# A one-layer hybrid decoder step on eight cores: weights loaded as contiguous pairs of blocks, constants packed, and a new order of work on all five engines

**Profiler page.** How to read it: one execution, slowest core, us unless ns; L and a number is a source line. 1 busy time by engine, 2 the same in 40 slices (tenths; PEclk the granted TensorE clock), 3 DMA queues, 4 the chain that set the end, 5 groups by cost and what they waited for, 6 DMA issues and landing times.

```text
span 369.2 us, 7838 instructions; the slowest of 8 cores (359.1 to 369.2 us)
## 1 busy us (share of the span) xinstructions
PE 326.2 (88%) x2794; PEld 232.8 (63%) x2794; DVE 270.2 (73%) x599; ACT 267.4 (72%) x521; POOL 222.7 (60%) x194
## 2 busy tenths in 40 slices
PE   1495998797699999999979999999999999999981
PEld 0374895544467877487736966686748775846840
DVE  0438877986867997689945997785577956897773
ACT  3359988676557997679855887587956995885842
POOL 6233461551678269825864479734976698648694
PEclk9999799999899999999989999999999999999998
DMA  7999999999663636272453434353016020350305
GB/s 202 308 321 294 262 236 316 249 254 214 163 196 112 160 128 213 88 194 77 104 183 123 143 88 164 114 202 116 3 57 229 29 87 0 116 173 0 115 28 199
DMA packets 37189, 57.76 MB, mean 156 GB/s; under 512 B 2848, under 2 KB 20128, under 8 KB 37152
## 3 DMA queue, kind: packets, MB, share of 16 engines
q1 hardware_dynamic: 37152, 57.28, 51.4%
HBM read 43.37 MB, written 13.89 MB: 155 GB/s over the span
## 4 chain that ended last, share of the span: by engine, by line
PE 44%; DVE 19%; DMA 16%; ACT 8%; issue 5%; SPq 4%; POOL 2%; POOLq 0%; DVEq 0%; ACTq 0%
PE bank L330 18%; PE bank L468 10%; PE bank L352 9%; DMA xin<-xp 5%; SPq L1120 4%; DMA idf<-c_idf 3%; DMA Spb<-smask 3%; DVE bb L776 2%; DMA xin<-xs 2%; DMA s0buf<-s 2%; DVE rcol L779 2%; DVE s0buf L880 2%; DVE Sst L861 2%; PE bank L315 1%; DVE t1all L910 1%
## 5 line engine op out<-in xcount | busy, mean ns | idle before, releaser
L330 PE MATMUL bank<-hT,w_in_sb 128*128 128x256 bf16 x1280 | 155.3, 278 | 4.7 <-DVE w_in_sb L749 3.7
L330 PEld LDWEIGHTS bank<-hT,w_in_sb 128*128 128x128 bf16 x1280 | 125.3, 100 | 23.8 <-issue 4.0
L352 PE MATMUL bank<-w_in_sb,hT 128*128 128x512 bf16 x256 | 60.5, 386 | 5.2 <-DVE w_in_sb L749 3.3
L468 PE MATMUL bank<-w_out_sb,mixT 128*128 128x512 bf16 x272 | 62.8, 379 | 1.6 <-DVE mixT L924 1.1
L1079 POOL TENSOR_TENSOR xres<-xres,gf_bc 128x1024 f32<-128x1024 f32 (+1 forms) x17 | 46.2, 2715 | 8.7 <-ACT xres L691 8.7
L1065 POOL TENSOR_TENSOR rso<-rso,mhalf 128x4 f32<-128x4 f32 x17 | 20.4, 1200 | 49.5 <-DVE rso L887 49.4
L352 PEld LDWEIGHTS bank<-w_in_sb,hT 128*128 128x128 bf16 x256 | 24.7, 99 | 33.5 <-issue 5.3
L468 PEld LDWEIGHTS bank<-w_out_sb,mixT 128*128 128x128 bf16 x272 | 25.9, 98 | 30.4 <-POOL mixT L1103 2.2
L932 DVE TENSOR_TENSOR xres<-bank,xres 128x512 f32<-128x512 f32 x34 | 23.2, 686 | 9.5 <-PE bank L468 9.4
L691 ACT ACTIVATE xres<-xres,rsf 128x1024 f32<-128x1024 f32 (+1 forms) x17 | 18.6, 1096 | 13.2 <-POOL rsf L1071 13.2
L679 ACT ACTIVATE mixT<-xres 128x1024 bf16<-128x1024 f32 x15 | 15.8, 1054 | 16.1 <-DVE xres L932 16.1
(11 more groups left out here) (189 smaller groups left out, 688.9 us busy)
## 6 DMA issues: line engine op xcount, KB each, us to landing
xin<-xp SPq DMA_DIRECT2D x16, 512.0 KB, 6.8
xres<-xp SPq DMA_DIRECT2D x16, 512.0 KB, 5.6
yp<-xres SPq DMA_DIRECT2D x14, 512.0 KB, 3.0
xres<-w_in SPq DMA_DIRECT2D x20, 256.0 KB, 8.6
s0buf<-s SPq DMA_DIRECT2D x16, 256.0 KB, 3.7
ss_o<-s0buf SPq DMA_DIRECT2D x16, 256.0 KB, 3.7
mixT<-w_in SPq DMA_DIRECT2D x8, 256.0 KB, 8.0
s0buf<-w_in SPq DMA_DIRECT2D x5, 256.0 KB, 8.1
```

What stands on the lines that cost most here:

```text
L330: mm = w.on(e.matmul(banks[bk][:, bl * 256:(bl + 1) * 256], w_in_sb[:, c, col:col + 128], hT[r % 2][:, c, :], start=(c == 0), stop=(c == 7 ...
L352: mm = w.on(e.matmul(banks[bk][:], src[:, c, :], w_in_sb[:, c, 512 * g:512 * g + 512], start=(c == 0), stop=(c == 7)), *room(bk))
L468: mm = w.on(e.matmul(banks[bk][:], mixT[yo(i) % 2][:, c, :], w_out_sb[:, c, 512 * hf:512 * hf + 512], start=(c == 0), stop=(c == 7)), g_mi ...
```

**Timings so far.**

- time, median of 3 runs: 368.91 us (368.86 to 369.57)
- the profiled execution: 370.72 us, span of its slowest core 369.2 us (cores 359.1 to 369.2)
- TensorE busy: 326.2 us (88%)
- VectorE / ScalarE / GpSimd busy: 270.2 / 267.4 / 222.7 us
- mean granted TensorE clock of core 3: 0.978
- DMA: 57.76 MB in 37,189 packets, mean 156 GB/s, 51.4% of the span of 16 engines

**Reference program.**

```python
def _mixer_layer(x, s0, lb, norm_g, w_in, hgrn_norm_g, sgu_ln_g, sgu_ln_b, w_s, b_s, w_out):
    h = _rms_norm(x, norm_g)
    proj = jnp.einsum('bld,de->ble', h, w_in)            # 1024 x 3584
    q, f, i, z_a, u, v, z_b = jnp.split(proj, splits, axis=-1)   # 512 columns each
    qf = silu(q); forget = lbr + (1.0 - lbr) * sigmoid(f)
    o_a, s_new = _hgrn2_chunked(qf, log(forget), 1.0 - forget, i, s0)
    o_a = _rms_norm(o_a, hgrn_norm_g) * silu(z_a)
    v_n = _layer_norm(gelu(v), sgu_ln_g, sgu_ln_b)
    o_b = gelu(u) * _chunk_spatial_mix(v_n, w_s, b_s) * silu(z_b)
    out = x + jnp.einsum('ble,ed->bld', concat([o_a, o_b]), w_out)   # 1024 x 1024
    return out, s_new, v_n[:, L - n_open:]
# run on x_prompt (8, 2048, 1024) with zero state and on x_sample (128, 8, 1024)
# with state_hgrn (1, 128, 4, 128, 128); then y = rms_norm(out, final_norm_g)
```

**Patch.** The host lays the weights out as 36 contiguous arrays of 128 x 1024, each a pair of blocks side by side, so that one transfer brings two blocks in rows of 4096 bytes where two transfers brought rows of 2048 bytes out of rows of 14336 or 4096. Six staging slots of 4096 bytes a partition take the place of twelve of 2048; a slot is free when both its blocks are cast. Spatial weights, their mask, the identity and the score mask become one transfer (`pack`), the three gains one, the two bias halves one. The sample states are stored row-wise, in rows of 2048 bytes where they were 512. The arithmetic is the same; the written order of tasks is new on every engine.

```diff
-    s0 = din("s0", [16, 4, 128, 128])
-    w_in = din("w_in", [D, DIN])
-    w_out = din("w_out", [D, D])
+    s0 = din("s0", [16, 128, 512])
+    wts = din("wts", [36, 128, 1024])
...
-    spat_d = din("spat", [128, 1024])
-    smask_d = din("smask", [128, 256])
+    pack_d = din("pack", [128, 1664])
...
-    ln_g = din("ln_g", [512])
-    ln_b = din("ln_b", [512])
-    fin_g = din("fin_g", [D])
-    c_idf = din("c_idf", [128, 128])
-    c_mask = din("c_mask", [128, 1024], U8)
+    gains_d = din("gains", [2048])
...
+        slots = [xres[0][:], xres[1][:]] + [stage[:, 1024 * k:1024 * k + 1024] for k in range(4)]
+        NSLOT = len(slots)
+
+        def wst(k):
+            return slots[k // 2 % NSLOT][:, 512 * (k % 2):512 * (k % 2) + 512]
...
             def weights(gi):
-                for c in range(8):
-                    k = 8 * gi + c
-                    if k >= NSLOT:
-                        w.wait_ge(*cast_of(k - NSLOT))
...
+                for pair in range(4 * gi, 4 * gi + 4):
+                    if pair >= NSLOT:
+                        on_act, on_dve = casts_of(pair - NSLOT)
+                        w.wait_ge(a_cast, on_act)
+                        w.wait_ge(v_cast, on_dve)
+                    ld(slots[pair % NSLOT], wts[pair], d_w[pair % NSLOT])
...
-            xl(0), xl(1), par_in(), weights(0), xl(SI), xl(2), weights(1), xl(3), weights(2), weights(3), mask_in(), weights(4), weights(5)
-            prep_in(), weights(6), bias_in(), weights(7), weights(8), const_in(), xl(4), s0l(0), vst(SI), xr(0), s0l(1), xl(5), s0l(2), s0x(1, 0)
-            xr(1), s0x(1, 1), s0x(1, 2), st(0), s0x(1, 3)
+            xl(0), par_in(), xl(1), weights(0), xl(SI), weights(1), xl(2), xl(3), weights(2), weights(3), prep_in(), bias_in(), weights(4)
+            weights(5), weights(6), weights(7), weights(8), const_in(), xl(4), s0l(0), vst(SI), s0l(1), s0l(2), xr(0), xl(5), xr(1), s0x(1, 0)
+            s0x(1, 1), s0x(1, 2), st(0), s0x(1, 3)
...
TensorE, first two rounds and one middle round:
-            xT(0), xT(1), F(0, 0), xT(SI), F(0, 1), FS(), QS(), Q(0, 0), xT(2), Q(0, 1), xT(3), ZAS(), F(1, 0), Q(1, 0), ZA(0, 0), F(1, 1), Q(1, 1)
-            ZB(0, 0), scores_sample(), ZBS(), U(0, 0), ZA(0, 1), V(0), ZB(0, 1), V(1), U(0, 1), US(), V(SI), scores(0), I(0), prepare(0), scores(1)
...
+            xT(0), xT(1), F(0, 0), xT(SI), F(0, 1), FS(), xT(2), Q(0, 0), Q(0, 1), QS(), xT(3), ZA(0, 0), F(1, 0), ZAS(), Q(1, 0), F(1, 1)
+            ZA(0, 1), ZBS(), ZB(0, 0), ZB(0, 1), Q(1, 1), US(), scores_sample(), U(0, 0), V(0), scores(0), V(1), U(0, 1), scores(1), I(0)
...
-                mix(s), o_turn(r), F(r, 0), scores(a), F(r, 1), scores(b), o_u(a), state(r, 0), ZA(r, 0), onT(s), mix(a), Q(r, 0), Q(r, 1)
-                out(s, 0), out(s, 1), onT(a), ZB(r, 0), o_u(b), mix(b), state(r, 1), ZA(r, 1), out(a, 0), out(a, 1), state(r, 2), ZB(r, 1), onT(b)
-                U(r, 0), U(r, 1), xT(n0), V(c), V(d), state(r, 3), I(c), out(b, 0), xT(n1), out(b, 1), I(d)
+                o_turn(r), mix(s), F(r, 0), scores(a), state(r, 0), F(r, 1), scores(b), o_u(a), Q(r, 0), mix(a), ZB(r, 0), ZA(r, 0), onT(s)
+                Q(r, 1), out(s, 0), onT(a), o_u(b), out(s, 1), ZA(r, 1), state(r, 1), out(a, 0), out(a, 1), I(c), mix(b), state(r, 2), ZB(r, 1)
+                U(r, 0), V(c), xT(n0), U(r, 1), onT(b), V(d), state(r, 3), out(b, 0), xT(n1), out(b, 1), I(d)
```

More of the change, by code:

```diff
@@ L132, in build_nc, with staged @@
         xin = sbn(2, "xin", [128, D])
-        xres = sbn(3, "xres", [128, D])
+        pack = sb("pack_sb", [128, 1664])
+        xres = sbn(2, "xres", [128, D]) + [pack[:, 0:1024]]
+        stage = sb("stage", [128, 4096])
+        def staged(k, pat="p (h t) -> p h t", **n):
+            return stage[:, 512 * k:512 * k + 512].bitcast(BF16).rearrange(pat, **n)
         xn = sb("xn", [128, D], BF16)
@@ L142, in build_nc @@
         dcolS = sb("dcolS", [128, 4, 16])
[L143 to L147, removed]
+        Qt, Kt, Kh, sza, gu = ([sb(n + "0", [128, 4, 256], BF16), staged(k, h=4)] for k, n in enumerate(("Qt", "Kt", "Kh", "sza", "gu")))
         szb = sb("szb", [128, 4, 256], BF16)
@@ L160, in build_nc @@
         Sst = sb("Sst", [128, 512])
-        Spb = sbn(2, "Spb", [128, 512], BF16)
+        Spb = [pack[:, 1024:1280].bitcast(BF16), sb("Spb1", [128, 512], BF16)]
         on = sbn(2, "on", [128, 512], BF16)
@@ L164, in build_nc @@
         rso = sbn(2, "rso", [128, 4])
-        mixT = sbn(2, "mixT", [128, 8, 128], BF16)
+        mixT = [staged(5 + k, "p (c t) -> p c t", c=8) for k in range(2)]
         t1all = sb("t1all", [128, 1024], BF16)
@@ L172, in build_nc @@
         rsf = sbn(2, "rsf", [128, 1])
-        idf = sb("idf", [128, 128])
-        mask = sb("mask", [128, 1024], U8)
+        idf = pack[:, 1280:1408]
+        mask = pack[:, 1408:1664].bitcast(U8)
         maskP, maskS = mask[:, 0:512], mask[:, 512:1024]
@@ L183, in build_nc @@
         lncol = sb("lncol", [128, 4, 4])
-        gf_bc = sb("gf_bc", [128, D])
-        g_bc = sb("g_bc", [128, 512])
-        b_bc = sb("b_bc", [128, 512])
+        gains = sb("gains_sb", [128, 2048])
+        gf_bc, g_bc, b_bc = gains[:, 0:1024], gains[:, 1024:1536], gains[:, 1536:2048]
         one_sq = sb("one_sq", [128, 128], BF16)
@@ L189, in build_nc @@
         WbdTb = sb("WbdTb", [128, 512], BF16)
-        C_P = sb("C_P", [128, 512])
-        C_S = sb("C_S", [128, 512])
-        s0buf = sbn(3, "s0buf", [128, 512])
+        C_PS = sb("C_PS", [128, 1024])
+        C_P, C_S = C_PS[:, 0:512], C_PS[:, 512:1024]
+        s0buf = sbn(2, "s0buf", [128, 512]) + [stage[:, 3584:4096]]
         s0b = sbn(2, "s0b", [128, 512], BF16)
@@ L225, in build_nc, with casts_of @@
         ACT_ALL, DVE_ALL = 27, 45
[L227 to L237, removed]
+        def casts_of(pair):
+            gi, j = divmod(pair, 4)
+            return 3 * gi + j, 5 * gi + j + 2
+        d_par, d_prep, d_bias, d_const, d_vp, d_vs, d_sp = (sem(n) for n in ("d_par", "d_prep", "d_bias", "d_const", "d_vp", "d_vs", "d_sp"))
         d_xin = [sem("d_xin%d" % k) for k in range(2)]
@@ L432, in o_turn @@
                 w.wait_ge(a_oq, 16)
-                w.wait_ge(d_const, 64)
+                w.wait_ge(d_prep, 16)
                 for h in range(4):
@@ L513, in tensor @@
+            ZA(0, 1), ZBS(), ZB(0, 0), ZB(0, 1), Q(1, 1), US(), scores_sample(), U(0, 0), V(0), scores(0), V(1), U(0, 1), scores(1), I(0)
+            prepare(0), V(SI), o_u(0), I(1), I(SI), prepare(1), V(2), I(2), mix(0), I(3), V(3), ZA(1, 0), onT(0), ZA(1, 1), mix(1), o_u(1)
+            state(1, 0), ZB(1, 0), ZB(1, 1), state(1, 1), out(0, 0), xT(4), out(0, 1), onT(1), state(1, 2), U(1, 0), U(1, 1), state(1, 3)
+            out(1, 0), xT(5), out(1, 1)
             for r in range(2, NR - 1):
                 (a, b), (c, d), (n0, n1), s = TILES[r - 1], TILES[r], following(r), SI if r == SQ else None
-                mix(s), o_turn(r), F(r, 0), scores(a), F(r, 1), scores(b), o_u(a), state(r, 0), ZA(r, 0), onT(s), mix(a), Q(r, 0), Q(r, 1)
@@ L522, in scalar @@
+            scores(12), F(7, 0), scores(13), F(7, 1), mix(12), o_u(12), Q(7, 0), Q(7, 1), onT(12), mix(13), o_u(13), out(12, 0), I(14), out(12, 1)
+            V(14), V(15), I(15), onT(13), U(7, 0), out(13, 0), out(13, 1), scores(14), U(7, 1), scores(15), o_u(14), ZB(7, 0), ZB(7, 1), ZA(7, 0)
+            mix(14), o_u(15), ZA(7, 1), mix(15), onT(14), out(14, 0), onT(15), out(14, 1), out(15, 0), out(15, 1)
         def scalar(e):
@@ L694, in bounds @@
                 w.on(e.activation(lncol[:, :, 1], lncol[:, :, 0], AF.Tanh, scale=0.5), v_lb, 1).then_inc(a_lb, 1)
[L696 to L701, removed]
+            bounds(), xsq(0), xsq(1), cast(0, 0), cast(0, 1), xsq(SI), F(0, 0), cast(1, 0), cast(1, 1), F(0, 1), xsq(2), FS(), ln(0), lnS()
+            cast(2, 0), xsq(3), cast(2, 1), Q(0, 0), cast(3, 0), QS(), Q(0, 1), ZA(0, 0), exps(0), cast(3, 1), F(1, 0), expsS(), ZAS(), cast(4, 0)
+            Q(1, 0), ZA(0, 1), F(1, 1), cast(4, 1), ZBS(), ln(1), ZB(0, 0), cast(5, 0), ZB(0, 1), cast(5, 1), cast(6, 0), Q(1, 1), gvv(0), US()
+            U(0, 0), cast(6, 1), gvv(1), U(0, 1), cast(7, 0), vh(0), cast(7, 1), gvv(SI), osq(0), vh(1), exps(1), vh(SI), cast(8, 0), cast(8, 1)
+            gvv(2), s0c(1, 0), xsq(4), gvv(3), ZA(1, 0), oq(1, 0), ZA(1, 1), osq(1), s0c(1, 1), s0c(1, 2), ZB(1, 0), oq(1, 1), vh(2), ZB(1, 1)
+            xsq(5), oq(1, 2), s0c(1, 3), fsq(0), U(1, 0), U(1, 1), vh(3), oq(1, 3), fsc(0)
             for r in range(2, NR - 1):
@@ L704, in scalar @@
                 (n0, n1), s = following(r), SI if r == SQ else None
[L705 to L710, removed]
+                s0c(r, 0), fsq(z), oq(r, 0), s0c(r, 1), osq(s), F(r, 0), osq(a), F(r, 1), ln(r), Q(r, 0), ZB(r, 0), Q(r, 1), osq(b), ZA(r, 0)
+                fsc(z), fsq(s), ZA(r, 1), s0c(r, 2), oq(r, 1), exps(r), xsq(n0), fsq(a), oq(r, 2), ZB(r, 1), s0c(r, 3), gvv(c), U(r, 0), xsq(n1)
```

(86 more changed lines are left out.)

47 lines of the change are left out of this document (10 added, 37 removed).

**Forecast.** Transfers bound the first 100 us, then TensorE to about 350 us, then a 19 us chain. Savings of 5 us (waits), 1 us (clock) and 1 us (middle order), with state rows and tail 0, gave minus 7: 362 us, range 353 to 369.5.

**After the run.** The edit cost 1.7% of the run time.

The changed kernel took 375.2 us (median of 4 runs, 373.77 to 376.1) against 368.88 us (median of 4, 368.56 to 369.57) for the kernel before. The ratio is 1.0167, with a 95% interval of 1.0133 to 1.02. All times are medians of executions in which no die fell into its slower clock state, and a ratio is estimated from such executions with its 95% interval, so it can differ a little from the quotient of two medians.

A forecast was written before the change was run, and what follows sets the result against it.

The forecast's parts named there:

- The new middle order: 1 us saved: Middle rounds: the new order saves little, 1 us, since TensorE stands still there for only about 5 us in 250.
- The way to the other side: Shared memory sets the transfer rate, and the middle order adds 1 us per round, five times: 373 us; slower given 0.17.
- The weights end 6 us earlier, 5 us of waits return: Head: weights end some 6 us earlier; half of 10.6 us of waits hanging on transfers returns, 5 us.
- the 6 us that I had counted here with the clock: Head: 5 us of returned waits plus 1 us because fuller TensorE work should hold the granted clock.
- Longer rows lift the rate by a tenth: Weight transfers in the head: longer, contiguous rows raise the DMA rate from 293 GB/s by a tenth, a guess.
- State rows: 0: Sample states: replacing the shorter state rows saves DMA time where DMA binds nothing, so 0 us.
- The tail keeps its chain: 0: Last 19 us, a chain with 9.6 us of TensorE idle: it stays, so 0 us saved.

**Why the prediction was wrong.**

The prediction said 362 us, faster by 7 us; the kernel took 375.2 us, slower by 6.3 us, which is also beyond the range of 353 to 369.5 us.

**The main cause, which the prediction did not have.** At the end of each of rounds 2 to 6 the new order issues VectorE's last layer-norm task of a tile, one element per partition, just after GpSimd has begun a multiply of 2.35 us. The task is held until the multiply ends and shows 2.25 us instead of 0.15; the same task of the tile before it is held in the same way, for 0.97 to 1.92 us. In rounds 3 and 4 ScalarE waits for the task and TensorE 1.84 us for ScalarE; in rounds 5 and 6 and behind the loop TensorE waits 1.14 to 2.40 us for VectorE itself. On the slowest core the held tasks make up 12.8 us of the chain that ended last. Behind ten of the sixteen waits for ScalarE the granted clock fell as well: on core 5 to 0.68 and 0.62 for 5 us. Round 4 went from 37.6 us to 39.1 on the two cores where the clock held and to 40.6 or 40.7 on the six where it fell. Three runs show the cause. With the GpSimd multiply cut to 8 of 1024 columns and every order kept, the kernel took 361.0 us, and round 4 37.0 us; the same cut in the kernel before changed nothing (ratio 1.0003). With the small tasks moved ahead of GpSimd's long ones, and all work done, it took 362.5 us. With the old order in the loop alone it took 362.5 us. The kernel before took 366.9 us beside these runs.

**"The new middle order: 1 us saved".** This is the step that failed. I argued that TensorE stood still for only about 5 us in 250, so that a new order had little to win. That bounds the gain and says nothing of the loss: a stage with no idle time has no bound on the other side. The five rounds went from 189.6 to 197.0 us on the mean of the cores, and the last part behind them from 60.5 to 62.8. Most of the order was not bad: with the small tasks ahead of GpSimd's long ones the rounds took 187.9 us, where the old order with the same layout took 188.4. That gain of 0.5 us, one profile each, is below the 1 us forecast.

**The way to the other side, "a wait of 1 us per round, 373 us".** The place was right, the size and the reason were not; five rounds of 1 us on 368.9 us are also 374 us and not 373. The waits were 1.1 to 2.4 us, and in part of the rounds the clock doubled their price. It was no new dependence, but one engine holding another that it shares nothing with in the program.

**"The weights end 6 us earlier, 5 us of waits return".** The last weights landed at 84.9 us on the mean of the cores, 1.8 us earlier than the 86.7 of before, and their last cast did not begin earlier: 88.2 us where it was 88.1 (on core 3 89.5 and 88.8). A slot now comes free only when both blocks of its pair are cast, and SyncE's waits for casts grew from 27.7 to 52.6 us on core 3, and to 54.7 with the new layout in the old order. The wait of 3.6 us for the normalised sums went away on core 3, while those for cast weights grew from 7.0 to 8.7 us. Of the 6 us that I had counted here with the clock, the profiles show 1.8 in the first part. That is less than the start of one and the same code varied: 113.5 us in the profile of the kernel before, 111.1 in that of the same kernel with the GpSimd multiply cut, whose start is identical. How much is the layout and how much the order of the start is not settled.

**"Longer rows lift the rate by a tenth".** They did not. From 20 to 60 us the mean rate of the eight cores was 286 GB/s in the changed kernel and 290 with the new layout in the old order, where it had been 285. The layout alone, with every order of before, still took 364.3 us, ratio 0.9939, so 0.6% or some 2.2 us less. **"State rows: 0".** This was probably too low for the slowest core. In the kernel before, core 3 lost time in rounds 2 and 3 (36.8 and 41.6 us where core 5 took 35.9 and 38.5), waiting up to 2.20 us for ScalarE ahead of a state task; with the layout alone all eight cores took 35.9 to 36.1 and 37.8 to 38.2 us. That the state rows did this was not tried alone.

**"The tail keeps its chain: 0".** It held for the order of the tail: in every run of the changed kernel with the hold taken out, the last part took 60.3 to 61.0 us with the new order as with the old. In the changed kernel it was 2.4 us longer, since round 6 hands its late tasks over.

What stays open is how much of the loss is due to the other new orders, which set what stands behind the hold. TensorE and ScalarE have the state task directly behind it, and GpSimd runs three long tasks in a row, which hold the first small task too. In the kernel before, with the two small tasks moved late, the same held task (2.31 us) made round 4 longer by 0.8 us only, and the kernel by 0.7%. The difference fits that reading, and no run took those orders apart.
